# Sums of squares in a dilated attention stage: squares as two rounded parts, taken at other places in the order of TensorE

**Profile.** The page is one execution under the profiler, slowest core; times in us unless marked ns, Lnnn a source line. Parts: engine busy times, 40 slices in busy tenths (PEclk is TensorE's granted clock), DMA queues, the critical chain, the costliest instruction groups (busy, mean ns, idle before and its releaser), DMA issues.

```text
span 3380.6 us, 60379 instructions
## 1 busy us (share of the span) xinstructions
PE 3205.2 (95%) x24258; PEld 2452.3 (73%) x24258; DVE 1946.2 (58%) x2455; ACT 1262.5 (37%) x2222; POOL 1278.4 (38%) x729
## 2 busy tenths in 40 slices
PE   6899899999999989999999998888899999999998
PEld 4456578887777767778887876666688887478887
DVE  7357566565455464656566685555476555753445
ACT  3444431224455555631224434333322224232232
POOL 0134344444655544344444432000155444044443
PEclk9999999999999999999999999988999999999999
DMA  7334145443433423245443221000155443023332
GB/s 278 92 92 119 57 137 194 147 169 114 134 119 112 119 83 109 74 134 192 149 168 115 79 73 46 10 13 19 34 193 194 133 159 104 16 88 99 93 100 81
DMA packets 280626, 375.42 MB, mean 111 GB/s; under 512 B 59830, under 2 KB 208858, under 8 KB 269146
## 3 DMA queue, kind: packets, MB, share of 16 engines
q1 hardware_dynamic: 276056, 358.39, 33.4%
q10 hardware_dynamic: 4354, 13.98, 1.1%
HBM read 356.57 MB, written 15.73 MB: 110 GB/s over the span
## 4 chain that ended last, share of the span: by engine, by line
PE 64%; issue 13%; DVE 8%; POOL 6%; DVEq 3%; ACT 2%; DMA 0%; ACTq 0%; POOLq 0%; SPq 0%
PE ps L542 10%; PE ps L546 10%; PE ps L543 10%; POOL w_lo L530 5%; PE ps L1981 2%; PE ps L1983 2%; PE ps L1982 2%; PE ps L1252 1%; PE ps L1168 1%; PE ps L2011 1%; PE ps L2013 1%; PE ps L2012 1%; PE ps L2021 1%; PE ps L2984 1%; DVE big L3243 1%
## 5 line engine op out<-in xcount | busy, mean ns | idle before, releaser
L530 POOL TENSOR_TENSOR w_lo<-w_raw,w_hi 128x1024 fp32r<-128x1024 f32 x288 | 713.1, 2476 | 994.9 <-ACT w_hi L521 994.9
L542 PE MATMUL ps<-h_hi,w_hi 128*128 128x512 f32 x2304 | 900.5, 391 | 16.8 <-ACT h_hi L753 7.2
L543 PE MATMUL ps<-h_hi,w_lo 128*128 128x512 f32 x2304 | 898.8, 390 | 0.0
L546 PE MATMUL ps<-h_lo,w_hi 128*128 128x512 f32 x2304 | 822.5, 390 | 0.0
L521 ACT ACTIVATE w_hi<-w_raw 128x1024 fp32r<-128x1024 f32 x288 | 305.6, 1061 | 1068.0 <-PE ps L546 1059.4
L542 PEld LDWEIGHTS ps<-h_hi,w_hi 128*128 128x128 f32 x2304 | 433.7, 188 | 111.5 <-issue 13.3
L546 PEld LDWEIGHTS ps<-h_lo,w_hi 128*128 128x128 f32 x2304 | 434.1, 188 | 90.5
L543 PEld LDWEIGHTS ps<-h_hi,w_lo 128*128 128x128 f32 x2304 | 433.9, 188 | 90.0
L1908 POOL TENSOR_TENSOR w_lo<-w_raw,w_hi 128x512 fp32r<-128x512 f32 x208 | 270.9, 1315 | 318.5 <-ACT w_hi L2174 316.9
L938 DVE TENSOR_TENSOR h_lo<-big,h_hi 128x512 fp32r<-128x512 f32 x100 | 243.1, 2431 | 227.9 <-ACT h_hi L521 227.9
L705 DVE SCALAR_TENSOR_TENSOR big<-yT,cond,big 128x2048 f32<-128x2048 f32 x63 | 178.2, 2829 | 83.4 <-DMA yT<-in_ada_w 83.1
(11 more groups left out here) (542 smaller groups left out, 5336.3 us busy)
## 6 DMA issues: line engine op xcount, KB each, us to landing
w_raw<-in_mlp_w SPq DMA_DIRECT2D x128, 512.0 KB, 3.6
yT<-in_ada_w SPq DMA_DIRECT2D x56, 1024.0 KB, 5.9
w_raw<-in_dil_w_in SPq DMA_DIRECT2D x192, 256.0 KB, 3.0
w_raw<-in_ffn_w_up SPq DMA_DIRECT2D x176, 256.0 KB, 3.0
w_raw<-in_ffn_w_down SPq DMA_DIRECT2D x44, 512.0 KB, 3.6
h_free<-in_ada_w SPq DMA_DIRECT2D x20, 1024.0 KB, 4.9
w_raw<-in_ab_w_in SPq DMA_DIRECT2D x70, 256.0 KB, 2.9
yT<-in_ada_w SPq DMA_DIRECT2D x32, 512.0 KB, 6.3
```

Source lines behind the costliest of these rows:

```text
L530: self.nc.gpsimd.tensor_tensor(self.w_lo[:, s, :], self.w_raw[:, s, :], self.w_hi[:, s, :].bitcast(F32), ALU.subtract).then_inc(sg["w_spli ...
L542: self.nc.tensor.matmul(out, w_hi, h_hi, start=start, stop=False)
L543: self.nc.tensor.matmul(out, w_lo, h_hi, start=False, stop=False)
L546: return self.nc.tensor.matmul(out, self.w_hi[:, s, lo:lo + P], self.h_lo[:, h, :], start=False, stop=stop)
```

**Starting point.**

| what | value |
|---|---|
| median of 3 runs | 3382.12 us (3377.88 to 3392.69) |
| the profiled execution | 3382.51 us, span 3380.6 us |
| TensorE (PE) busy | 3205.2 us, 95% of the span |
| VectorE (DVE) busy | 1946.2 us, 58% |
| ScalarE (ACT) busy | 1262.5 us, 37% |
| GpSimd (POOL) busy | 1278.4 us, 38% |
| mean granted TensorE clock | 0.98 of full speed |

**Task.**

```python
def rms_norm(x, g):
    xf = x.astype(jnp.float32)
    y = xf * lax.rsqrt(jnp.mean(xf * xf, axis=-1, keepdims=True) + EPS)
    return (y * g.astype(jnp.float32)).astype(x.dtype)
...
def dilated_mixer(h, pos, w_in, g_q, g_k, rel_bias, w_o):
    B, S, _ = h.shape
    proj = (h @ w_in).reshape(B, S, N_DIL_GROUPS, 3, DIL_HEADS, DIL_HEAD_DIM)
    outs, lses = [], []
    for gi, (window, dilation) in enumerate(DIL_GROUPS):
        q = rms_norm(proj[:, :, gi, 0], g_q[gi])
        k = rms_norm(proj[:, :, gi, 1], g_k[gi])
        v = proj[:, :, gi, 2]
        table = rel_bias[:, gi * DIL_HEADS:(gi + 1) * DIL_HEADS]
        o, lse = dilated_group(q, k, v, pos, table, window, dilation)
        outs.append(o)
        lses.append(lse)
    o_all = jnp.stack(outs, axis=0)
    wts = jax.nn.softmax(jnp.stack(lses, axis=0), axis=0)
    o = jnp.einsum('gbsh,gbshd->bshd', wts.astype(o_all.dtype), o_all)
    return o.reshape(B, S, DIL_HEADS * DIL_HEAD_DIM) @ w_o
```

**Modification.** Each pair's squares are written twice by ScalarE, once in float32 (`sq`) and once rounded (`sq_hi`). A new VectorE operation, `square_rest`, writes their difference, rounded (`sq_lo`). The block matrix is copied once in rounded form. `square_sums` takes two `fp32r` matmuls, one for each part, in place of one float32 matmul. The query sums move behind the first half of the key projection, and the key sums behind the outputs. `square_rest` stands in VectorE's program behind `turned` for the keys, and behind `raw` (and, in the third group, `finished`) for the queries.

```diff
+        self.blk_r = sb("blk_r", [P, P], F32R)
...
+        sq_hi = nc.alloc_sbuf_tensor_at("sq_hi", [P, SEQ], F32R, offset=self.at_tmp + 4 * 5 * SEQ)[:]
+        sq_lo = nc.alloc_sbuf_tensor_at("sq_lo", [P, SEQ], F32R, offset=self.at_big + 4 * 20480)[:]
...
             def square_sums(kind, p):
...
-                nc.tensor.matmul(self.ps[:, "qk".index(kind), :], blk, sq, start=True, stop=True).then_inc(sg[f"ss_{kind}"], 1)
+                nc.tensor.matmul(self.ps[:, "qk".index(kind), :], blk_r, sq_hi, start=True, stop=False)
+                pe.wait_ge(sg[f"sq_rest_{kind}"], sg.at(f"sq_rest_{kind}", 8 * g + j + 1))
+                nc.tensor.matmul(self.ps[:, "qk".index(kind), :], blk_r, sq_lo, start=False, stop=True).then_inc(sg[f"ss_{kind}"], 1)
...
                 score(g, j, 0)
-                square_sums("q", p + 1)
                 if p in HAND:
                     hand_over(*HAND[p])
+                if p == 22:
+                    square_sums("q", 23)
                 project("k", p + 2, 0)
+                if p < 22:
+                    square_sums("q", p + 1)
                 if 1 <= p <= 8:
                     outputs(0, p - 1, 1)
...
                 if SU[g] == 2:
                     score(g, j, 1)
+                    outputs(g, j, 0)
                     square_sums("k", p + 2)
-                    outputs(g, j, 0)
                     project("q", p + 2, 0)
...
                     spread_fade(g, j)
+                    outputs(g, j, 0)
                     square_sums("k", p + 2)
-                    outputs(g, j, 0)
                     project("q", p + 2, 1)
...
-                nc.scalar.activation(sq, qs if kind == "q" else ks, ACT.Square).then_inc(sg[f"sq_{kind}"], 1)
+                nc.scalar.activation(sq, qs if kind == "q" else ks, ACT.Square)
+                nc.scalar.activation(sq_hi, qs if kind == "q" else ks, ACT.Square).then_inc(sg[f"sq_{kind}"], 1)
...
             round_to(6)
+            nc.scalar.activation(blk_r, self.c["blk64"][:], ACT.Copy)
             square("k", 0)
...
+            def square_rest(kind, p):
+                if p >= 24:
+                    return
+                v.wait_ge(sg[f"sq_{kind}"], sg.at(f"sq_{kind}", p + 1))
+                nc.vector.tensor_tensor(sq_lo, sq, sq_hi.bitcast(F32), ALU.subtract).then_inc(sg[f"sq_rest_{kind}"], 1)
...
                 raw("k", p + 2)
                 turned(g, j, 0, 1)
+                square_rest("k", p + 2)
                 if p == 23:
                     rows_out(6)
                 evict(va)
...
                     raw("q", p + 2)
                     if g == 2:
                         finished(j)
+                square_rest("q", p + 2)
                 if j == 5 and g < 2:
                     rows_lo(g + 1, range(4))
                 evict(vb)
```

More of the change, by code:

```diff
@@ L179, in __init__ @@
         self.reset = sb("reset", [P, SEQ])
+        self.at_tmp = nc.sbuf_base
         self.tmp = sb("tmp", [P, 6, SEQ])
+        assert nc.sbuf_base == self.at_tmp + 4 * 6 * SEQ
         self.ps = ctx.enter_context(nc.psum_tensor("ps", [P, 8, SEQ], F32))
         self.small = sb("small", [P, P])
+        self.blk_r = sb("blk_r", [P, P], F32R)
         assert nc.sbuf_base <= at_hi
@@ L1727, in dilated @@
         qs, ks, sq = (self.work(19456 + 512 * n, (SEQ,)) for n in range(3))
+        sq_hi = nc.alloc_sbuf_tensor_at("sq_hi", [P, SEQ], F32R, offset=self.at_tmp + 4 * 5 * SEQ)[:]
+        sq_lo = nc.alloc_sbuf_tensor_at("sq_lo", [P, SEQ], F32R, offset=self.at_big + 4 * 20480)[:]
+        blk_r = self.blk_r[:]
         bias = self.work(15360, (4, SEQ))
@@ L1932, in _ @@
         def _(pe):
-            ident, blk = self.c["ident"][:], self.c["blk64"][:]
+            ident = self.c["ident"][:]
             at = [0]
@@ L2442, in _ @@
             raw("q", 0)
+            square_rest("k", 0)
+            square_rest("q", 0)
             v.wait_ge(sg["ada_sum"], sg.at("ada_sum", 3))
@@ L2452, in _ @@
             raw("k", 1)
+            square_rest("k", 1)
             scale("k", 1)
             raw("q", 1)
+            square_rest("q", 1)
             for p in range(24):
@@ L2527, in dilated @@
                   h_split=24, h_hi=16 + KT, h_lo=KT, ada_sum=3, out_full=6, made=KT)
-        sg.over(raw_q=24, raw_k=24, sq_q=24, sq_k=24, ss_q=24, ss_k=24, root_q=24, root_k=24, ready_q=24, ready_k=24,
+        sg.over(raw_q=24, raw_k=24, sq_q=24, sq_k=24, ss_q=24, ss_k=24, sq_rest_q=24, sq_rest_k=24, root_q=24, root_k=24, ready_q=24, ready_k=24,
                 scores=32, added=64, maxed=64, probs=64, probs_T=64, probsT_in=64, pv=32, v_out=12, v_ready=6, o_out=8,
```

**After the run.** Run time went up by 0.52%.

The changed kernel takes 3399.78 us in the median of 5 runs (3391.68 to 3409.44); the kernel before, 3382.12 us in 5 runs beside it. The ratio is 1.0052, with an interval of 1.0033 to 1.0070: slower by half a per cent, where 0.995 was forecast. The profiled execution of the changed kernel took 3391.68 us.

The account below looks back on a forecast made before the run. The prediction took TensorE to bound the loop over pairs. It summed about 23 + 4 - 8, some 15 to 19 us less, to 3366 us, 8 times in 10 between 3356 and 3379.

Parts of the forecast that it names:

- 23 us saved by cheaper sums: Loop over pairs, TensorE: 48 sums as two rounded matmuls each save 0.4 to 0.55 us apiece, 19 to 26 us.
- 4 us saved by moving them: Loop over pairs: moving the sums later removes the 3.7 us in which TensorE waited for the squares.
- 8 us lost: Six or so step boundaries without value projections: score additions start 1 to 2 us later, giving back 6 to 10 us.
- the sums are on TensorE's path and get cheaper: Loop over pairs: TensorE bounds the time, so replacing a float32 sum by two rounded matmuls saves 0.4 to 0.55 us.
- TensorE's wait for the squares: Loop over pairs: the 3.7 us in which TensorE waited for the squares should go when the sums move later.
- The sums themselves now stand late enough: On TensorE: the moved sums stand late enough despite one more square of 0.63 us and a difference of about 0.69 us.
- Where value projections lie between, this is hidden: Step boundaries with value projections: VectorE's query-square work waiting for both squares ahead of score additions costs nothing.
- more where GpSimd disturbs it: On VectorE: the new difference takes about 0.69 us, and longer where GpSimd disturbs it, with no size given.
- The loss in the short steps: Six or so boundaries without value projections: additions start 1 to 2 us later, giving back 6 to 10 us in all.
- The rival that the prediction gave 0.07: Nearly all 24 steps: additions delayed some 1.5 us, beyond the slack, costing 36 us against 23 saved; 3395 us; chance 0.07.

**Why the prediction was wrong.**

The main cause of the half per cent: a new VectorE instruction, the difference that gives the squares' low part, stands in program order ahead of the next step's score additions, and in the second group of heads it comes too late for them. In good part that is because the key sums had been moved behind the attention outputs, and the chain from them to the copy of the query projection moved with them. With all 48 differences left out (the second matmul of a sum then read the rounded squares again, so the sums came out twice as large) and everything else of the change kept, the kernel took 3380.2 us, 0.9994 of the kernel before, against 1.0052 with them; with them kept and the key sums of the second and third group put back ahead of the outputs, the ratio was 1.0000.

- The sum of the prediction was 23 us saved by cheaper sums, 4 us saved by moving them, 8 us lost. All three terms missed, and the loop over pairs shows by how much. It took 550.6 us before. With the sums moved but left in float32 it took 555.6 us: the move cost 5.0 us where 4 were to be saved. With the rounded squares and the two cheaper matmuls added, but no difference, it took 549.9 us: that step gave 5.7 us where 23 were counted, the largest miss. With the difference, which is the whole change, it took 566.0 us: the difference cost 16.1 us where 8 were counted. These are single traces, and since the parts act on each other, another order of adding them would share out the 15.3 us otherwise; the ratios of the whole kernels, 1.0020, 0.9994 and 1.0052, go up and down in the same way.
- That the sums are on TensorE's path and get cheaper was right where nothing else was late. In the first group the interval from scores to scores fell from about 12.5 to 12.0 us, 0.5 us a sum, and the group from 211.2 to 204.6 us, 0.41 us for each of its 16 sums. Elsewhere the saving was counted too high: a key sum behind float32 work still took 0.68 us (0.43 and 0.25), against 0.86 for the two matmul instructions of a float32 sum. And in the third group's long steps, with the key sums put back, two sums saved only 0.34 to 0.43 us together, as TensorE waited up to 0.6 us for the exponentials there. TensorE's wait for the squares, 3.7 us before, was to vanish; it still came to 2.8 us.
- "The sums themselves now stand late enough" holds for what a sum needs: TensorE waited 0.5 us in all for the differences. But no term of the prediction looked at who waits for a sum's result. A key sum releases the root on ScalarE, then VectorE's scaling, the join (it adds a group's outputs to those of the groups before), and, behind those in VectorE's order, the copy of the query projection. At one boundary between two steps of the second group that copy ended 1.8 us ahead of the scores before, and 0.6 us ahead after.
- "Where value projections lie between, this is hidden", said of the difference that has to wait for both squares, is the step that failed: it put at nothing what the runs show as the largest loss. The boundaries behind the first four steps of the second group, all of which have value projections, lost 2.3 to 2.9 us each, read from scores to scores, 10.4 us together; with the differences left out they were 0.4 us shorter than before, each. At one of them two squares (0.63 and 0.61 us) came behind the late copy and then the difference, which took 1.78 us, not the median of 0.70, while GpSimd's mask additions, 2.53 us for two, ran. It ended 2.4 us behind the start of the scores. At the four the additions started 1.2 to 2.2 us later than before. The price of the difference, 0.69 us, "more where GpSimd disturbs it", was named, but the sum had nothing for it at these boundaries.
- The loss in the short steps, which the prediction did expect (6 to 10 us over six boundaries), was there: 4.8 and 1.3 us behind the two of the second group, and 2.6 us behind the two of the third that project further queries, 8.7 us in all.
- What followed on TensorE: its waits in the second group rose by 14.2 us, from 11.7 to 25.9. Those for the exponentials rose by 5.7 us, those for group statistics that VectorE copies behind its additions by 6.4, those for the low parts of the next group's activations by 3.9, and 1.8 us of waits for squares went. Behind the longest of these waits the clock was at its lower level, as the last section shows, and the mean granted clock of the group fell from 0.98 to 0.93; over 215.1 and 197.2 us, 15.1 us and 3.9 us of full clock were missing, so at most some 11 us more, part of it spent in waits anyway. Against these stand the cheaper sums, 16 times some 0.4 us. As an estimate, 14.2 + 11 - 6.4 makes 18.8 us where 17.9 was measured.
- The two halves of the change are not a sum of two costs. In the second group the new places with float32 sums cost 1.1 us, the split (squares in two rounded parts, with the difference) at the old places 5.0 us, both together 17.9 us. At two of the four boundaries above neither half alone cost over 0.1 us, and both together 2.3 and 2.9 us; at the other two the split alone cost 1.6 and 1.7 us of 2.8 and 2.4. The gain takes both halves too: the first group gained 0.7 us from the places, nothing from the split, 6.6 us from both. Over the loop the halves cost 5.0 and 6.4 us, together 15.3; over the whole kernel each alone measured 1.0020 and 1.0019.
- The rival that the prediction gave 0.07, additions late beyond the slack in nearly all 24 steps and 3395 us, came near the measured 3399.8 us in part by luck. Most of the loss stood at those four boundaries and in the short steps, while the first group gained 6.6 us, and neither the late key sums nor GpSimd's share was in that rival.

What stays open: even without the differences the kernel is not faster than before (0.9994), though the first group gains 5.8 us. The second and third give back 2.4 and 2.7 us. In the third, six waits of TensorE of about 0.43 us for the late join make 2.6 us. They go with the key sums: 2.6 us too with the places alone, 0.6 with the key sums put back. In the second, TensorE's wait for the low parts of the next group's activations was 6.2 us there against 2.3 before. It goes with the query sums: 5.6 us with the places alone, 5.5 with the key sums put back, 2.6 with all sums at their old places; that they no longer fill the gap there would fit. But two intervals of the second group were 1.3 and 1.9 us longer without the differences, where the places alone cost 0.1 us, and no run separates the second square from the cheaper sums there.

**What to carry to other kernels.**

Before an instruction is moved later on the busiest engine, follow its result, not its input: list what it releases, and what stands behind that in the program order of each engine, up to the next instruction that the busiest engine needs. A cheap new instruction on an engine with much idle time is paid for where it stands in that engine's order; here 48 of them, 0.7 us each in the median, cost about 16 us in the loop, largely because VectorE's idle time ahead of the additions (3.02 us at one boundary) was already spent on the later chain: with the key sums alone put back, the loop took 12.4 us less. And a saving counted on the busiest engine is a saving only where no other input is late: 48 cheaper sums gave 5.7 us of the 23 counted. Cutting the loop by its groups showed at once that one part of the change gained and another lost; the whole span hides that.

**What the runs showed of the hardware that was not expected.**

- A VectorE subtraction with both inputs in SBUF took 0.70 us in the median and 1.78 us beside GpSimd's additions (1158.28 to 1160.81 us): it started at 1159.58 us, during the second addition, and finished 0.6 us behind that one's end. GpSimd's next two differences then took 2.98 us, against 2.54 us at the same place before. The Trainium skill, SBUF — State Buffer, section "SBUF: two separate sides", says that VectorE with two SBUF inputs and GpSimd reading SBUF share a port pair under a lock for the whole instruction; the trace agrees, with 1.78 against 0.70 us.
- Some waits of TensorE of 2 us and more cost more than themselves. In the changed kernel's chain of waits (start us, us, what), behind a wait of 1.99 us:

```profile
1165.52 1.11 PE ps L2056 x4
...
1167.06 0.43 PE ps L1988
...
1169.38 0.23 PE ps L1988
```

The four transposes took 1.11 us where they took 0.66 us behind a wait of 1.14 us before the change (at 1141.44 us), and the matmuls were 0.43 us apart until about 1169.1 us, then 0.23. The granted clock was 1.00 of full speed in the 2 us up to 1165.5, 0.53 from there to 1169.1 and 1.00 from 1169.1 to 1172: the lower of the two clock levels, 1.2 GHz, and then 2.4 GHz. Behind each of the seven waits of 1.99 to 4.57 us in the second group the granted clock was 0.50 to 0.73 in the 3 us that followed. From 1111 to 1199 us it was 1.00 in the mean before the change and 0.92 after it. Not every such wait cost more than itself: in the first group one of 2.39 us before the change (it ended at 983.9 us) and one of 1.98 us after it (at 981.5) were followed by 3 us at 1.00.
